# Two-layer trunk on one core: one-hots and gate products laid out with four tokens side by side in two groups, where eight stood side by side

**Trace summary.** The page is one execution under the profiler, slowest core; times in us unless marked ns, Lnnn a source line. Parts: engine busy times, 40 slices in busy tenths (PEclk is TensorE's granted clock), DMA queues, the critical chain, the costliest instruction groups (busy, mean ns, idle before and its releaser), DMA issues.

```text
span 3610.8 us, 61810 instructions
## 1 busy us (share of the span) xinstructions
PE 3423.8 (95%) x20514; PEld 3203.5 (89%) x20516; DVE 2209.9 (61%) x3937; ACT 992.8 (27%) x1823; POOL 1296.9 (36%) x871
## 2 busy tenths in 40 slices
PE   4999899898999999999989998989999999999998
PEld 3999879898999999987879997879999999999877
DVE  6498533785566557766246975348936655677662
ACT  3334323354322220011033343234542222200110
POOL 1333213378522333333113332124883233333330
PEclk7999999999988999999989999989998899999999
DMA  5477313245445897689635772123454469866994
GB/s 216 149 250 253 125 47 128 82 152 187 170 150 175 325 333 260 227 309 418 260 130 187 249 232 88 65 99 105 164 195 163 146 224 330 326 235 228 364 417 148
DMA packets 172874, 750.39 MB, mean 208 GB/s; under 512 B 19056, under 2 KB 23536, under 8 KB 138992
## 3 DMA queue, kind: packets, MB, share of 16 engines
q1 hardware_dynamic: 128304, 467.98, 37.5%
q0 software_dynamic: 36864, 268.45, 19.9%
q10 hardware_dynamic: 7616, 12.85, 1.1%
HBM read 745.53 MB, written 3.67 MB: 207 GB/s over the span
## 4 chain that ended last, share of the span: by engine, by line
PE 88%; DVE 4%; issue 3%; POOL 2%; ACT 2%; DMA 0%; ACTq 0%; DVEq 0%; POOLq 0%; SPq 0%
PE bank L696 26%; PE bank L505 16%; PE bank L506 16%; PE bank L510 16%; PE bank L688 10%; POOL split_lo L380 1%; PE bank L600 1%; PE bank L621 1%; ACT split_hi L375 1%; DVE h_lo L1165 1%; PE bank L654 1%; PE bank L526 0%; DVE waste L396 0%; PE bank L495 0%; DVE raw L396 0%
## 5 line engine op out<-in xcount | busy, mean ns | idle before, releaser
L380 POOL TENSOR_TENSOR split_lo<-raw,split_hi 128x1024 fp32r<-128x1024 f32 x306 | 790.1, 2584 | 1317.7 <-ACT split_hi L375 1317.1
L505 PE MATMUL bank<-h_hi,split_hi 128*128 128x256 f32 (+1 forms) x3712 | 1140.2, 325 | 67.1 <-DVE h_lo L1165 63.3
L506 PE MATMUL bank<-h_lo,split_hi 128*128 128x256 f32 (+1 forms) x3712 | 1116.8, 319 | 0.0
L696 PE MATMUL bank<-act_t,raw 128*128 (+1 forms) x4096 | 952.9, 389 | 5.7 <-DVE act_t L1527 2.6
L375 ACT ACTIVATE split_hi<-raw 128x1024 fp32r<-128x1024 f32 x512 | 543.1, 1061 | 1435.1 <-PE bank L510 1162.8
L696 PEld LDWEIGHTS bank<-act_t,raw 128*128 128x128 f32 x4096 | 784.8, 195 | 137.8 <-issue 33.3
L505 PEld LDWEIGHTS bank<-h_hi,split_hi 128*128 128x128 f32 x3712 | 745.5, 201 | 87.2 <-DVE h_lo L1165 79.8
L506 PEld LDWEIGHTS bank<-h_lo,split_hi 128*128 128x128 f32 x3712 | 750.4, 202 | 1.7
L510 PE MATMUL bank<-h_hi,split_lo 128*128 128x256 f32 (+1 forms) x3712 | 627.1, 312 | 25.7 <-POOL split_lo L380 25.7
L510 PEld LDWEIGHTS bank<-h_hi,split_lo 128*128 128x128 f32 x3712 | 575.2, 197 | 29.3 <-POOL split_lo L380 29.3
L380 DVE TENSOR_TENSOR split_lo<-raw,split_hi 128x1024 fp32r<-128x1024 f32 x206 | 258.5, 1255 | 552.8 <-ACT split_hi L375 552.4
(11 more groups left out here) (173 smaller groups left out, 2440.9 us busy)
## 6 DMA issues: line engine op xcount, KB each, us to landing
raw<-panels SPq DMA_DIRECT2D x768, 512.0 KB, 3.4
mod_raw<-mod_panels SPq DMA_DIRECT2D x96, 512.0 KB, 4.4
raw<-mod_panels SPq DMA_DIRECT2D x16, 512.0 KB, 5.3
bias<-bias_in ACTq DMA_DIRECT2D x16, 256.0 KB, 2.6
rowbuf<-rows,row_ring POOLq DMA_INDIRECT x256, 7.9
silu_c<-c_in SPq DMA_DIRECT2D x3, 1024.0 KB, 5.4
dft<-dft_in ACTq DMA_DIRECT2D x2, 1152.0 KB, 6.1
subk<-sub_keys ACTq DMA_DIRECT2D x2, 1024.0 KB, 6.7
```

Of the source, the lines that this page charges most:

```text
L380: eng.tensor_tensor(col(split_lo, s % 2, D), col(raw, slot, D), col(split_hi, s % 2, D).bitcast(F32), ALU.subtract).then_inc(lo_ready[s], 1)
L505: mm(out, w_hi, rhs(rhs_hi, kk), start=(kk == 0), stop=False)
L506: mm(out, w_hi, rhs(rhs_lo, kk), start=False, stop=False)
L696: m = mm(col(bank[4 + kk // 2], kk % 2, TD), col(col(raw, s, D), kk, P), act_t[:, bass.ds(act_at * TD, TD)], start=False, stop=last and kk ...
```

**Old kernel.**

| what | value |
|---|---|
| time, median of 3 (lowest to highest) | 3611.63 us (3610.23 to 3613.88) |
| profiled execution: its time, its span | 3612.62 us, 3610.8 us |
| TensorE matmuls (PE), busy | 3423.8 us (95%) |
| TensorE weight loads (PEld), busy | 3203.5 us (89%) |
| VectorE (DVE), busy | 2209.9 us (61%) |
| ScalarE (ACT), busy | 992.8 us (27%) |
| GpSimd (POOL), busy | 1296.9 us (36%) |
| granted TensorE clock, mean | 0.953 |

**Task.**

```python
def peer_ffn(h, w_pq, sub_keys, peer_u, peer_v):
    ...
    top_s, pos = lax.top_k(cand_s, PEER_TOPK)
    e_idx = jnp.take_along_axis(cand_i, pos, axis=-1).reshape(T, PEER_HEADS * PEER_TOPK)
    gate = jax.nn.softmax(top_s, axis=-1).reshape(T, PEER_HEADS * PEER_TOPK)
    ...
        ub = jnp.take(peer_u, ib, axis=0).astype(jnp.float32)
        a = jnp.einsum('tkd,td->tk', ub, xb.astype(jnp.float32))
        a = jax.nn.gelu(a, approximate=False) * gb
        vb = jnp.take(peer_v, ib, axis=0).astype(jnp.float32)
        return jnp.einsum('tk,tkd->td', a, vb).astype(xb.dtype)
```

**Modification.** Before, the one-hots of 8 tokens lie interleaved: column j of token t is element 8 j + t of a bf16 buffer, so that neighbouring columns of one token are 16 bytes apart. After it, the 8 tokens form two groups of 4, and column j of token t within its group is element 4 j + t: neighbouring columns of one token are 8 bytes apart. The table of indices against which the tokens are compared shrinks likewise. The comparisons remain one VectorE instruction each, over a pattern with one dimension more; the product with the gates becomes two instructions, one for each group. The number, the order and the sizes of the matmuls stay as they are; they read their operands at the other stride.

```diff
+SIDE = 4
...
-    index, o = place("index", o, BATCH * P, BF16)
+    index, o = place("index", o, SIDE * P, BF16)
...
                 for t in range(BATCH):
-                    w = col(hot2, u % 2, BATCH * P).rearrange("p (j t) -> p t j", t=BATCH)[:, t, :]
-                    parts = col(hot1, u % 2, BATCH * PARTS * CHUNK).rearrange("p (j t) -> p t j", t=BATCH)[:, t, :]
+                    seat_of = lambda h: h.rearrange("p (g j t) -> p g t j", g=BATCH // SIDE, t=SIDE)[:, t // SIDE, t % SIDE, :]
+                    w = seat_of(col(hot2, u % 2, BATCH * P))
+                    parts = col(hot1, u % 2, BATCH * PARTS * CHUNK)
                     for c in range(PARTS):
-                        last = mm(col(bank[2 + u % 2], t, CHUNK), w, col(parts, c, CHUNK), start=(c == 0),
+                        last = mm(col(bank[2 + u % 2], t, CHUNK), w, seat_of(col(parts, c, BATCH * CHUNK)), start=(c == 0),
                                   stop=(c == PARTS - 1))
...
+                sides = BATCH // SIDE
+                tokens = (turn * SLOTS + u) * BATCH
                 for out, w, row, c0, done in ((eq1, CHUNK, 0, chunk * CHUNK, eq_ready),
                                               (hot2, P, 1, 0, hot2_ready)):
-                    V.tensor_tensor(col(out, u % 2, BATCH * w).rearrange("p (j t) -> p j t", t=BATCH),
-                                    index[:, c0 * BATCH:(c0 + w) * BATCH].rearrange("p (j t) -> p j t", t=BATCH),
-                                    route_t[:, bass.ds((turn * SLOTS + u) * BATCH + row * TD, BATCH)].unsqueeze(1)
-                                    .broadcast_to([P, w, BATCH]), ALU.is_equal).then_inc(done, 1)
+                    shape = [P, sides, w, SIDE]
+                    V.tensor_tensor(col(out, u % 2, BATCH * w).rearrange("p (g j t) -> p g j t", g=sides, t=SIDE),
+                                    index[:, c0 * SIDE:(c0 + w) * SIDE].rearrange("p (j t) -> p j t", t=SIDE)
+                                    .unsqueeze(1).broadcast_to(shape),
+                                    route_t[:, bass.ds(tokens + row * TD, BATCH)].rearrange("p (g t) -> p g t", t=SIDE)
+                                    .unsqueeze(2).broadcast_to(shape), ALU.is_equal).then_inc(done, 1)
                 dve.wait_ge(eq_ready, batch + 1)
-                shape = [P, PARTS, CHUNK, BATCH]
-                V.tensor_tensor(col(hot1, u % 2, BATCH * PARTS * CHUNK).rearrange("p (c j t) -> p c j t", c=PARTS, t=BATCH),
-                                col(eq1, u % 2, BATCH * CHUNK).rearrange("p (j t) -> p j t", t=BATCH)
-                                .unsqueeze(1).broadcast_to(shape),
-                                gate_t[:, :].rearrange("p (c t) -> p c t", c=PARTS)
-                                [:, :, bass.ds((turn * SLOTS + u) * BATCH, BATCH)]
-                                .unsqueeze(2).broadcast_to(shape), ALU.mult).then_inc(hot1_ready[u % 2], 1)
+                shape = [P, PARTS, CHUNK, SIDE]
+                for g in range(sides):
+                    last = V.tensor_tensor(
+                        col(hot1, u % 2, BATCH * PARTS * CHUNK).rearrange("p (c g j t) -> p c g j t", c=PARTS, g=sides,
+                                                                          t=SIDE)[:, :, g, :, :],
+                        col(col(eq1, u % 2, BATCH * CHUNK), g, SIDE * CHUNK).rearrange("p (j t) -> p j t", t=SIDE)
+                        .unsqueeze(1).broadcast_to(shape),
+                        gate_t[:, :].rearrange("p (c t) -> p c t", c=PARTS)[:, :, bass.ds(tokens + g * SIDE, SIDE)]
+                        .unsqueeze(2).broadcast_to(shape), ALU.mult)
+                last.then_inc(hot1_ready[u % 2], 1)
```

More of the change, by code:

```diff
@@ L1386, in _ @@
             order.step(V.memset(zeros[:, :], 0.0), hold=True)
-            order.step(V.tensor_copy(index[:, :].rearrange("p (j t) -> p j t", t=BATCH),
-                                     iota[:, :].unsqueeze(2).broadcast_to([P, P, BATCH])), hold=True)
+            order.step(V.tensor_copy(index[:, :].rearrange("p (j t) -> p j t", t=SIDE),
+                                     iota[:, :].unsqueeze(2).broadcast_to([P, P, SIDE])), hold=True)
             with dve.Fori(0, COUNT["pq"]) as i:
```

**Forecast.** TensorE was taken to set the pace in both stretches. Gains of 64 x 1.0 + 64 x 1.2 = 141 us, less some 20 us of waits for VectorE, took 3611.63 us to 3490 us, range 3425 to 3590 us.

**After the run.** The kernel now needs 5.7% less time.

The changed kernel takes 3406.79 us (3406.1 to 3407.49), beside 3611.47 us before (the median of four executions; the 3611.63 us ahead of the prediction is of three): a ratio of 0.9432, interval 0.9416 to 0.9449, which is 204.7 us less. Its profiled execution took 3407.49 us with a span of 3405.7 us; the mean granted clock rose from 0.953 to 0.975. In the rows of after, L690 is the gate matmul (L688 before), L698 `outputs_v` (L696), L506, L507 and L511 `scores_u` (L505, L506, L510), L1513 the comparisons (L1508), L1521 the product (L1514), L381 the split into low parts (L380).

The account below looks back on a forecast made before the run.

Parts of the forecast that it names:

- the stride as the limit: Gate matmuls, 118 ns each and 10% of the chain: strided reading of the one-hots limits them; the change halves that stride.
- the size of the step: Gate matmuls: if half the cost goes, about 60 ns each, a batch of 24 about 1.4 us less of some 7.1.
- which operand: Gate matmuls: moving side only 64 columns, so strided one-hots taken as the limit, with their weight loads at 146 ns.
- two hits in a 16-byte line: Operand reads in SBUF: one hit a line at 16 bytes' stride, two at 8; no profile row showed it.
- Where the clock is at its lower level ... I count no gain: Both stretches, mean clocks 0.84 and 0.94: gain a batch cut to about 1.0 us in the first, 1.2 in the second.
- the waits for VectorE: TensorE waiting for VectorE: gives some 20 us back from the 141 us gain.
- the rival, VectorE at half its speed: Runs of four halve VectorE's comparison and product speed, 2.1 us more a batch; near 3640 us; slower had chance 0.12.
- 5.25 us: VectorE's need a batch in the second stretch, one added start of 0.15 us included, beside TensorE's 5.7 us.

**Why the gain came, and why the prediction fell short of it.**

**The main cause.** The gate matmuls waited for the reading of their moving operand, whose 64 columns lay 16 bytes apart. At 8 bytes a matmul takes 62 ns in place of 121. With the moving side alone put back at 16 bytes the kernel took 3604.13 us, 0.9975 of the kernel before, at 118 ns a matmul; with the weights alone put back it took 3409.38 us, 0.943, at 62 ns. At 4 bytes a matmul took 31 ns, at the upper level of the clock: over these three strides the time halves with the stride. All of the gain lies in the two stretches of each layer in which batches of 24 gate matmuls alternate on TensorE with panels, of scores in the first and of outputs in the second.

**Right: the stride as the limit, and the size of the step.** The prediction took half the cost away, "about 60 ns", or 1.4 us a batch of 24 matmuls; that was an assumption, for which it had no row at another stride. Its cost of before, 118 ns, came from a share of the chain rounded to 10%; 10.3% of 3610.8 us, for 3072 matmuls, give 121. Measured were 62 ns; by the busy time in the first stretch (99.7 to 53.1 us) and the share in the chain of work that ended last in the second (43.9% of 212.5 to 30.4% of 156.75 us) that is 46.6 and 45.6 us a layer, 184 us in all.

**Wrong: which operand.** It set the moving side aside as only 64 columns, took the strided reading of the one-hots as the limit and gave the weight loads, at 146 ns, as its row. Put back at 16 bytes' stride, the weight loads show 162 ns each and cost no time (3409.38 us beside 3406.79). The Trainium skill (SBUF — State Buffer, Door 1: The DMA port swizzle) was cited for reads that want two hits in a 16-byte line. This trace does not bear that out as the point where a moving operand is read at full pace: with two hits a line a matmul took 62 ns, with four 31.

**Wrong, and the step that put the time out of the range: "Where the clock is at its lower level ... I count no gain".** It took the mean clock of before, 0.84 and 0.94 in the two stretches, as the gate matmuls' own and as given, and cut 1.4 us to 1.0 and 1.2 us a batch, 38 us less over 128 batches. Both halves failed. The gate matmuls of before were hardly ever at the lower level: by the trace's clock, no time between the first and the last of any batch of layer 1 was, and under 1% of it in both layers; the work behind them was. And where a batch did meet the lower level, it gained as much. The rows are single batches, by their gate matmuls alone, two of the kernel before and two of the changed one (us; busy us of PE and PEld, granted clock, DMA share, GB/s); from 2.86 to 1.46 us near the lower level, from 2.88 to 1.47 at the upper:

```profile
2726.39:2729.25 2.86, 2.86 (x24) 2.84 (x24) 0.60 0.51 126
1045.13:1048.01 2.88, 2.88 (x24) 2.85 (x24) 1.00 0.90 336
...
948.36:949.82 1.46, 1.46 (x24) 1.46 (x24) 0.53 0.69 129
1007.91:1009.38 1.47, 1.47 (x24) 1.47 (x24) 1.00 0.20 78
```

And the clock was itself an outcome: it fell just behind slow gate matmuls, and the scores or outputs that followed paid for it (in the kernel before, 16 matmuls of the outputs took 5.11 us behind one batch and 3.46 behind another). After the change it is 0.95 and 1.00. TensorE's other work got shorter by 19.6 us in the first stretch (114.3 to 94.7 us of busy time without the gate matmuls) and by 10.3 us in the second (119.2 to 108.9 us of the chain), 60 us over both layers. Computing every table of gates twice at 8 bytes' stride, so that they took 3.0 us a batch as before the change, left the clock at 1.00 in both stretches and gave 3537.68 us: not the time spent on narrow matmuls, but their being held up for operands, goes with the lower clock. What in the chip ties the two no run shows.

**Too small: the waits for VectorE.** It gave 20 us for them, without a working; measured were 44 us, all in the first stretch, where TensorE's idle time rose from 1.5 to 23.4 us a layer. Not the new layout brought them: VectorE's work a batch in the second stretch is 4.80 us beside 4.76 before, and its runs of four are as fast as runs of eight were, so that the rival, VectorE at half its speed and 3640 us, was far off. (The prediction had 5.25 us: it divided windows of 225 and 230 us by 32 batches, where the stretches are 215.5 and 212.5 us, which also made its batches of 7.1 us too long; they took 6.7.) In the first stretch GpSimd splits every other panel, and VectorE's one-hots that fall into such a split stand still. The timeline of the changed kernel (start us, us, engine) shows one comparison of 0.41 us (L1513), and one that starts during a split (L381) and ends 0.28 us after it:

```profile
996.75 3.56 POOL L381 TENSOR_TENSOR split_lo<-raw,split_hi 128x1024 fp32r<-128x1024 f32 x1 [3.86 <-ACT split_hi L376]
...
997.99 2.60 DVE L1513 TENSOR_TENSOR eq<-index,route_t 128x512 bf16<-128x512 bf16 x1
...
1003.79 0.41 DVE L1513 TENSOR_TENSOR eq<-index,route_t 128x512 bf16<-128x512 bf16 x1
```

Over that stretch this comparison's mean is 1123 ns, against 418 in the second stretch, 22 us a layer; the two products add 10 us (725 ns against 558, 62 of them). One by one, ten of the 31 comparisons of 512 elements took 2.6 us and five of the products 2.75, and each of these met one of the 16 splits; all others took at most 0.42 and 0.60 us. Before the change it also happened, to five instructions (a mean of 632 ns for this comparison), but VectorE had time to spare. The Trainium skill (SBUF — State Buffer, SBUF: two separate sides) says that a VectorE instruction with two SBUF inputs and a GpSimd instruction that reads SBUF exclude each other for a whole instruction; the rows above agree, but no run here took GpSimd's splits away, so this part is read from the trace and not shown by an experiment.

**The sum.** Gate matmuls 184 us, other TensorE work 60 us, less 44 us of waits, and about 4 us in the rest of the kernel: 204 us, where 204.7 were measured. The prediction had 141 less 20.

**What to carry to other kernels.**

When short matmuls keep the same spacing at both levels of the granted clock (here 24 in 2.86 and 2.88 us), look at the stride of the moving operand first, and change the two operands separately to see which one is paid for. Read the clock under the matmuls that the change acts on, not the mean of the stretch, and price the change with the clock as an outcome: a stretch whose clock is low behind held-up matmuls gives back time in its neighbours too. And stop where the next engine begins: at 4 bytes the matmuls halved once more, while VectorE, then busy for 100% of both stretches, kept the time at 3415 us (a single execution).

**What the runs showed of the hardware that was not expected.**

- A bf16 matmul of 64 moving columns took 118, 62 and 31 ns at strides of 16, 8 and 4 bytes of its moving operand (118 with the weights at 8 bytes, 121 with both at 16). With the moving side at 8 bytes the stride of the 128 weight columns changed only the load's own duration (162 ns at 16 bytes, 117 at 8).
- At 16 and 8 bytes that spacing was the same at both levels of the clock; at 4 bytes it was not. A batch of 24 took 1.25 us, 52 ns a matmul, at the lower level there, and 0.74 us at the upper, as these two batches show (window; us, busy us of PE and PEld, granted clock, DMA share, GB/s):

```profile
1025.33:1026.58 1.25, 1.25 (x24) 1.25 (x24) 0.50 1.03 275
1400.04:1400.78 0.74, 0.74 (x24) 0.74 (x24) 1.00 0.77 172
```

- The granted clock was lower with 24 held-up matmuls a batch (0.84 and 0.94 in the two stretches) than with 48 unhindered ones in the same time (1.00 and 1.00). It also fell in the first stretch of the changed kernel (0.95), where TensorE stood idle for 23.4 of 171.25 us; with 4 bytes' stride and 42.5 us of idle time it was 0.92 there.
- VectorE's bf16 product took 955 ns for 1536 elements, 547 for 768 and 345 for 384 (medians): a start of about 0.14 us and 0.53 ns an element, with inner runs of eight, four or two.
